# A two-layer hybrid denoising backbone on eight cores: an opening that follows the transfers, an output projection by halves inside an attention, and a last sub-layer in blocks of 512, 256 and 256

### What does this kernel compute?

```python
D_MODEL, D_FF, DEPTH, SEQ, DEC_SEQ, PAST_LEN = 1024, 2816, 2, 256, 1024, 512

def even_mixer(h, w_in, q_g, k_g, w_out, ctx_kv):        # layer 0
    f, q, k, v = jnp.split(h @ w_in, [512, 1024, 1152], axis=-1)
    q, k = rms_norm_head(q, q_g), rms_norm_head(k, k_g)  # 8 query heads, 2 key heads of 64
    if ctx_kv is None: attn = block_attention(q, k, v)
    else:   # latents: axial rope on q, k; the 512 cached context keys and values are appended
        attn = block_attention(rope(q), concat(rope(k), ctx_kv[0]), concat(v, ctx_kv[1]))
    return concatenate([fourier_mix(f), attn], axis=-1) @ w_out, k, v

def conv_mixer(h, w_in, conv_w, w_out):                  # layer 1
    bg, cg, xin = jnp.split(h @ w_in, 3, axis=-1)
    return (bg * conv3_centred(cg * xin, conv_w)) @ w_out

def conv_ffn(h, w_up, conv_w, w_down):
    a, g = jnp.split(conv3_centred(h @ w_up, conv_w), 2, axis=-1)
    return (jax.nn.silu(g) * a) @ w_down

# each layer l, for context (cond c_ctx) and latents (cond c):
sh1, sc1, g1, sh2, sc2, g2 = jnp.split(silu(cond) @ w_ada[l] + b_ada[l], 6)
x = layer_norm(ALPHA * x + g1 * mixer(x * (1 + sc1) + sh1), ln_g[l, 0], ln_b[l, 0])
x = layer_norm(ALPHA * x + g2 * conv_ffn(x * (1 + sc2) + sh2), ln_g[l, 1], ln_b[l, 1])
```

### Which lines change?

Three parts, made together.

1. Opening. The loads of the Fourier weights are put between those of `ada`, the context's chunks are modulated as soon as the slice that holds their scale is there, and the context's Fourier features are summed chunk by chunk in six banks while slices still come in. The latents' x comes after the weights and on GpSimd's queue, is modulated in tiles 2 and 3 of `qkv_pass`, and the latents' Fourier features are made two tiles at a time in tiles 4 to 7, through one bank. The load of the latents' cosine table and the places of the remaining `ada` slices move.
2. Latents' attention. The context's output projection is done for tokens 0 to 511 (units 1 to 38) and then for tokens 512 to 1023 (units 45 to 83), with weights that have a place of their own; each half has its own statistics and norm. The latents' output projection comes ahead of the context's feed-forward instead of after it, and the modulation of layer 1 is spread over all units.
3. Last sub-layer. Blocks of 512, 256 and 256 tokens; seven of the eight slices of `w_down` are loaded once, into memory that the context's finished activations leave, and the eighth into a slot. Its norm subtracts the mean ahead of the reciprocal root and multiplies after it.

```diff
...
-MOD_ACT = (2, 4, 7)
+MOD_ACT = (2, 5)
+MOD_ACT_1 = {1: 2, 4: 3}
+MOD_DVE_1 = {2: (0, 2), 3: (3, 5, 6, 7)}
+SCALE_IN = (2, 3, 3, 3, 4, 4, 4, 5)
+F1_AT = {4: (0, 1), 5: (2, 3), 6: (4, 5), 7: (6, 7)}
...
-    return [(0, 512), (512, 512)] if (l, h, which) == LAST else [(0, 1024)]
+    return [(0, 512), (512, 256), (768, 256)] if (l, h, which) == LAST else [(0, 1024)]
...
-    order = [(("ada", 0, s), ("ada", 0, s)) for s in range(6)]
-    order += [(("f", k), ("f", 1, 7)) for k in range(2)]
+    first = [(("ada", 0, s), ("ada", 0, s)) for s in range(6)]
+    f = [(("f", k), ("f", 1, 7)) for k in range(2)]
+    order = first[0:3] + f[0:1] + first[3:5] + f[1:2] + first[5:6]
     order += [(("qkv", k), ("qkv", 1, 7)) for k in range(2)]
     order += [(("ada", 0, s), ("ada", 0, s)) for s in range(6, 16)]
...
+        if (l, h, "ffn") == LAST:
+            return [(("dn", l, h, 7), ("pr", l, h, "ffn", 2, 7))]
+        return [(("dn", l, h, d), ("pr", l, h, "ffn", 0, d)) for d in range(8)]
...
-    order += out(0, 0)
     order += [(("ada", 1, s), ("ada", 1, s)) for s in range(16)]
-    order += up(0, 0) + out(0, 1) + down(0, 0) + up(0, 1) + down(0, 1)
+    order += out(0, 1) + up(0, 0) + down(0, 0) + up(0, 1) + down(0, 1)
...
-ADA_AT = {2: 6, 4: 7, 6: 8}
-ADA_AT.update({8 + i: 9 + i for i in range(7)})
+ADA_AT = {3: 6, 6: 7}
+ADA_AT.update({8 + i: 8 + i for i in range(8)})
...
-ADA1_AT = {6: 0, 14: 1, 22: 2, 30: 3, 38: 4, 46: 5, 52: 6, 56: 7, 60: 8, 62: 9, 64: 10, 68: 11, 72: 12, 74: 13, 78: 14,
-           85: 15}
+ADA1_AT = {12 * j + 4 + 4 * i: 2 * j + i for j in range(8) for i in range(2)}
+HALVES = ((1, 38), (45, 83))
...
+    span, done, g = {u: (0, 0, 0) for u in range(UNITS)}, {}, 0
+    for half, (u0, u1) in enumerate(HALVES):
+        end = 64 * half + 64
+        for u in range(u0, u1 + 1):
+            a = min(end, g + (4 if u % 12 == 0 else 0))
+            b = min(end, a + (4 if u % 12 == 0 else 2 * (u % 2)))
+            if u == u1:
+                b = end
+            span[u] = (g, a, b)
+            for n in range(g, b):
+                if n % 8 == 7:
+                    done[half, n % 64 // 8] = u
+            g = b
+    assert g == 128
...
+DOWN_AT = {9: 0, 10: 2, 11: 1, 12: 3, 14: 4, 16: 5, 18: 6}
...
+    xin1 = [xs_[1][:, c, :] for c in range(6)] + [rstd_sb, nmr_sb]
...
+    def down_at(d):
+
+        if d < 2:
+            return hh[0][:, :, :].rearrange("p c t -> p (c t)")[:, DFF * d:DFF * (d + 1)]
+        x0 = xs_[0][:, :, :].rearrange("p c t -> p (c t)").bitcast(BF16)
+        return x0[:, DFF * (d - 2):DFF * (d - 1)]
+
+    def wo_first(g):
+        return ACTR[:, 2048 * g:2048 * (g + 1)]
...
-        def f_pass(h):
-            for i in range(8):
-                b = i % 4
-                claim([b], ("fS", h, i))
+        def f_step(h, i, k, b):
+
+            pe.wait_ge("w", "f", k // 4)
+            pe.wait_ge("md", h, k)
+            w = wslot("f", k // 4)[:, 512 * (k % 4):512 * (k % 4) + 512]
+            ins = mm(bank(b), hh[h][:, k, i * 128:(i + 1) * 128], w, start=k == 0, stop=k == 7)
+            if k == 7:
+                ins.then_inc(*C.inc("pe_done", "f", h, i))
+
+        def f_tile(h, i, b):
+
+            claim([b], ("fS", h, i))
+            for k in range(8):
+                f_step(h, i, k, b)
+
+        def opening():
+
+            for i in range(6):
+                claim([i], ("fS", 0, i))
+            for s in range(6):
+                claim([6 + s % 2], ("modraw", 0, s))
+                ada_mms(0, s, bank(6 + s % 2)[:, 0:6], True)
                 for k in range(8):
-                    pe.wait_ge("w", "f", k // 4)
-                    pe.wait_ge("md", h, k)
-                    w = wslot("f", k // 4)[:, 512 * (k % 4):512 * (k % 4) + 512]
-                    ins = mm(bank(b), hh[h][:, k, i * 128:(i + 1) * 128], w, start=k == 0, stop=k == 7)
-                ins.then_inc(*C.inc("pe_done", "f", h, i))
+                    if SCALE_IN[k] == s:
+                        for i in range(6):
+                            f_step(0, i, k, i)
+            f_tile(0, 6, 6)
+            f_tile(0, 7, 7)
...
                     transposes((g - 2) // 8, (g - 2) % 8)
+                for n in F1_AT.get(g, ()):
+                    f_tile(1, n, 7)
...
         def output_part(g0, g1):
 
             for g in range(g0, g1):
-                d, t, kc = g // 16, g % 16 // 8, g % 8
+                t, d, kc = g // 64, g % 64 // 8, g % 8
                 if kc == 0:
-                    claim([6 + t], ("z" if t else "zh", 0, 0, "mix", 0, d))
+                    claim([6 + d % 2], ("z", 0, 0, "mix", 0, d) if t else ("zh", d))
...
-                ins = mm(bank(6 + t), w[:, w0 + 128 * kc:w0 + 128 * kc + 128], hh[0][:, kc, 512 * t:512 * t + 512],
-                         start=kc == 0, stop=kc == 7)
+                ins = mm(bank(6 + d % 2), w[:, w0 + 128 * kc:w0 + 128 * kc + 128],
+                         hh[0][:, kc, 512 * t:512 * t + 512], start=kc == 0, stop=kc == 7)
...
-            claim([6, 7], ("varh", t))
+            K = NORMS[0]
+            claim([6, 7], ("var",) + K if t else ("varh",))
             pe.wait_ge("cbf")
-            pe.wait_ge("zab", 0, 0, "mix", 0)
+            pe.wait_ge(*(("zab",) + K if t else ("zabh",)))
             mm(bank(6), onesD, zab[:, 512 * t:512 * t + 512], start=True, stop=True)
-            pe.wait_ge("sab", 0, 0, "mix", 0)
+            pe.wait_ge(*(("sab",) + K if t else ("sabh",)))
             ins = mm(bank(7), onesD, sab[:, 512 * t:512 * t + 512], start=True, stop=True)
-            ins.then_inc(*C.inc("pe_done", *(("st", 0, 0, "mix", 0) if t else ("sth",))))
+            ins.then_inc(*C.inc("pe_done", *(("st",) + K if t else ("sth",))))
...
                 if u % 12 == 0:
                     jb = u // 12
                     output_part(g0, g1)
-                    if 0 < jb < 6:
+                    if jb > 0:
                         turn_back(1, jb - 1)
                     output_part(g1, g2)
-                    claim([value_bank(jb), value_bank(jb) + 1], ("attn", 1, jb))
+                    claim([VALUES, VALUES + 1], ("attn", 1, jb))
...
                 if u in ADA1_AT:
-                    ada_mms(1, ADA1_AT[u], bank(value_bank(u // 12))[:, 300 + 6 * raw:306 + 6 * raw], False)
+                    ada_mms(1, ADA1_AT[u], bank(VALUES)[:, 300 + 6 * raw:306 + 6 * raw], False)
                     raw += 1
-                if u >= 72 and u % 12 == 3:
-                    turn_back(1, u // 12 - 1)
-                if u in (OUT_END + 5, OUT_END + 8):
-                    stats_half(0 if u == OUT_END + 5 else 1)
+                for t in range(2):
+                    if u == OUT_END[t] + 4:
+                        stats_half(t)
...
-        for s in range(6):
-            claim([s % 4], ("modraw", 0, s))
-            ada_mms(0, s, bank(s % 4)[:, 0:6], True)
-        f_pass(0)
-        f_pass(1)
+        opening()
         qkv_pass()
         attention_prompt()
         attention_sample()
+        project(0, 1, "mix", 8, 1)
         ffn_up(0, 0)
-        project(0, 1, "mix", 8, 1)
         project(0, 0, "ffn", NHC, 2)
         ffn_up(0, 1)
         project(0, 1, "ffn", NHC, 2)
...
+        def modulate(h, c, x):
+
+            act.wait_ge("x", h, c)
+            act.wait_ge("a1s", SCALE_IN[c])
+            activate(hh[h][:, c, :], x, AF.Identity, scale=dvs(0, h, A1S, c),
+                     bias=mod[:, 0, 2 * c + h:2 * c + h + 1]).then_inc(*C.inc("act_done", "md", h, c))
 
...
         def qkv_pass():
             for g in range(16):
                 h, i = divmod(g, 8)
-                if g == 0:
-                    for c in range(8):
-                        act.wait_ge("md", 1, c)
+                for c, at in MOD_ACT_1.items():
+                    if at == g:
+                        modulate(1, c, xin1[c])
                 qkv_tile(g)
...
-                             bank(6 + i % 2).rearrange("p (c s n) -> p c s n", s=2, n=128), AF.Copy).then_inc(
+                             bank(6).rearrange("p (c s n) -> p c s n", s=2, n=128), AF.Copy).then_inc(
                         *C.inc("act_done", "Gb", 0, i))
+                    for n in F1_AT.get(g, ()):
+                        f_copy(1, n, 7)
                 else:
                     activate(GS[:, i // 2, i % 2, :], bank(6), AF.Copy).then_inc(*C.inc("act_done", "Gb", 1, i))
...
+        def root_half(t):
+
+            K = NORMS[0]
+            rs = rstd_sb[:, 512 * t:512 * t + 512]
+            act.wait_ge(*(("var",) + K if t else ("varh",)))
+            act.wait_ge("eps")
+            activate(rs, rs, AF.Ln, bias=epsln[:, 0:1]).then_inc(*C.inc("act_done", "lnvarh", t))
+            act.wait_ge("lnvarh", t)
+            activate(rs, rs, AF.Exp, scale=-0.5).then_inc(*C.inc("act_done", "rstdh", t))
+
...
-                        cast(0, 0, "mix", 0, d)
-                root_first(u)
+                for t in range(2):
+                    for d in range(8):
```

(195 more changed lines are left out.)

242 lines of the change are left out of this document (115 added, 127 removed).

### What does the profiler show before the change?

One profiled execution on the slowest core, in us unless ns is written; L12 is line 12 of the kernel. 1 busy time (PEld: TensorE's weight loads), 2 busy tenths in 40 slices (PEclk: granted clock), 3 DMA queues, 4 the chain that ended last, 5 costly groups with the idle time before them and its releaser, 6 DMA issues.

```text
span 1546.6 us, 21824 instructions; the slowest of 8 cores (1541.8 to 1546.6 us)
## 1 busy us (share of the span) xinstructions
PE 1427.4 (92%) x8144; PEld 668.7 (43%) x8144; DVE 1044.5 (68%) x1078; ACT 656.7 (42%) x724; POOL 482.2 (31%) x379
## 2 busy tenths in 40 slices
PE   0577979899999999999999999999999999999994
PEld 0234544454444444444444444444444444444442
DVE  0126863377877777999723876977998525999547
ACT  0234478884444332555411433324555313444323
POOL 1013712212443623344422004004444322344431
PEclk9989999969999999999999999999999999999997
DMA  9965527796444543444544425434444533555693
GB/s 184 221 165 101 105 36 111 109 158 153 80 76 74 94 84 55 69 82 74 102 77 82 76 41 103 75 55 69 82 70 84 97 65 63 113 111 114 110 172 109
DMA packets 39767, 150.77 MB, mean 97 GB/s; under 512 B 5360, under 2 KB 7920, under 8 KB 39408
## 3 DMA queue, kind: packets, MB, share of 16 engines
q0 software_dynamic: 29584, 124.14, 47.5%
q1 hardware_dynamic: 10080, 25.24, 5.2%
HBM read 264.05 MB, written 9.44 MB: 177 GB/s over the span
## 4 chain that ended last, share of the span: by engine, by line
PE 84%; DVE 5%; DMA 3%; ACT 3%; SPq 3%; issue 2%; DVEq 0%; ACTq 0%
PE psall L376 84%; DMA x<-xT 3%; SPq L1642 3%; DVE convr L1051 2%; ACT x L805 1%; ACT convr L805 1%; DVE convr L1160 1%; DVE x L1051 1%; DVE convr L1060 0%; PE psall L664 0%; DVE x L1054 0%; DVE h L1060 0%; DVE actr L1051 0%; DVE x L1060 0%; DVE actr L1060 0%
## 5 line engine op out<-in xcount | busy, mean ns | idle before, releaser
L376 PE MATMUL psall<-h,slot 128*128 128x512 bf16 x3840 | 843.7, 380 | 1.7 <-DVE x L1054 1.7
L376 PEld LDWEIGHTS psall<-h,slot 128*128 128x128 bf16 x3840 | 373.4, 98 | 446.5 <-issue 6.8
L1054 DVE SCALAR_TENSOR_TENSOR convr<-psall,vec,convr 128x1023 f32<-128x1023 f32 (+1 forms) x352 | 447.1, 1279 | 70.1 <-ACT convr L805 51.1
L376 PE MATMUL psall<-actr,slot 128*128 128x512 bf16 x1664 | 360.8, 379 | 2.4 <-DVE x L1054 2.4
L805 ACT ACTIVATE convr<-psall,vec 128x1024 f32<-128x1024 f32 x176 | 196.1, 1114 | 296.5 <-POOL actr L1538 170.7
L376 PEld LDWEIGHTS psall<-actr,slot 128*128 128x128 bf16 x1664 | 162.7, 98 | 199.2 <-issue 3.4
L1054 DVE SCALAR_TENSOR_TENSOR x<-psall,dv,x 128x1024 f32<-128x1024 f32 (+1 forms) x80 | 85.1, 1068 | 210.6 <-PE psall L376 210.5
L1538 POOL TENSOR_TENSOR actr<-convr 128x1024 bf16<-128x1024 f32 x88 | 208.4, 2369 | 9.6 <-ACT convr L805 5.9
L805 ACT ACTIVATE convr<-x 128x1024 f32<-128x1024 f32 (+1 forms) x72 | 69.2, 962 | 275.7 <-DVE x L1054 267.4
L1529 POOL DMA_DIRECT2D slot<-w_up x88 | 50.9, 578 | 385.1 <-PE psall L376 378.8
L1051 DVE TENSOR_TENSOR x<-x,rstd 128x1024 f32<-128x1024 f32 (+1 forms) x144 | 168.0, 1173 | 3.6
(11 more groups left out here) (76 smaller groups left out, 661.9 us busy)
## 6 DMA issues: line engine op xcount, KB each, us to landing
slot<-w_up POOLq DMA_DIRECT2D x88, 512.0 KB, 5.2
slot<-w_down POOLq DMA_DIRECT2D x40, 704.0 KB, 7.1
slot<-w_ada POOLq DMA_DIRECT2D x32, 768.0 KB, 10.1
x<-xT SPq DMA_DIRECT2D x24, 512.0 KB, 29.9
slot<-w_conv POOLq DMA_DIRECT2D x16, 768.0 KB, 7.6
slot<-w_out POOLq DMA_DIRECT2D x16, 512.0 KB, 5.2
yT<-x SPq DMA_DIRECT2D x8, 512.0 KB, 2.7
yT<-x SPq DMA_DIRECT2D x16, 256.0 KB, 2.0
```

What stands on the lines that cost most here:

```text
L376: return pe.e.matmul(*a, **k)
L1054: return dve.e.scalar_tensor_tensor(out=out, in0=in0, scalar=scalar, in1=in1, op0=op0, op1=op1)
```

### How long did it take before?

| what | value |
|---|---|
| time, median of 3 (lowest to highest) | 1547.34 us (1547.16 to 1547.94) |
| the profiled execution: time; span of its slowest core | 1548.18 us; 1546.6 us |
| busy: TensorE, VectorE, ScalarE, GpSimd | 92%, 68%, 42%, 31% |
| TensorE busy by stretch: 0 to 60, 60 to 100, 100 to 200 us | 7.3, 31.9, 84.4 us |
| TensorE, ScalarE busy from 222 to 348 us (latents' attention) | 113.5, 107.1 of 126 us |
| TensorE granted clock: 222 to 300, 300 to 348 us | 0.98, 0.72 |
| TensorE busy from 360 to 500 us, and from 1440 to 1520 us | all of it |
| starts of a qkv tile's matmuls and of the next group (8 of 512 columns and 8 of 256) | 104.57, 107.17 us |
| waits of TensorE for `ada` loads in the opening | 45.3 us in 6 |

### What was expected?

Three stretches, the opening, the latents' attention and the end, were taken as not bound by a full TensorE, which has no gap in between. 1547.3 - 20 (opening) - 1 (attention) - 7 (end) = 1519 us, range 1507 to 1533 us.

### What happened to the run time?

The edit hardly moved the run time (+0.31%).

| | before | after |
|---|---|---|
| time, median | 1547.39 us | 1552.55 us |
| ratio to before, 95% interval | | 1.0031 (1.0019 to 1.0043) |
| span of the slowest core | 1546.6 us | 1551.1 us |

A forecast was written before the change was run, and what follows sets the result against it.

The forecast's parts named there:

- ScalarE has as much to do after; gain 0 to 2 us: Latents' attention: ScalarE, busy 107 of 126 us before, keeps as much work, so the change gains 0 to 2 us.
- Opening: Start of the kernel: reordered loads let qkv start 37 us earlier; after what is given back, net gain 20 us.
- The early qkv tiles: Opening: qkv, which started near 102 us, starts 37 us earlier because the latents' x lands near 80 us.
- The give-back: Opening: moved latent matmuls lengthen tiles 4 to 7 by 12 us; modulation in tiles 2 and 3 and later slices cost some 5.
- End: Last sub-layer: a shorter norm, less the cost of finer blocks, gives net 7 us.
- the norm: After the last projection: VectorE operations halve at 256 columns (5 us); early mean and smaller ScalarE steps save 3 us.
- the blocks: Last sub-layer: matmuls of 256 columns cost half of 512, so the blocks cost TensorE 1 us or so.
- The strongest way to the other side: Opening gives all back and VectorE falls behind in the 256-wide blocks: 1552 us; chance of slower 0.04.

### Why the prediction of 1519 us was wrong

The main cause of the slowdown is the second part, the output projection by halves in the latents' attention. With it undone and the other two parts kept, the kernel took 1533.73 us, 0.9903 of before (0.9888 to 0.9917) instead of 1.0031. Two mechanisms make up most of it, shown by taking each away. With both taken away the kernel took 0.9921 of before, 17 us less than the changed kernel; 1.6 us of these are not theirs (point 4).

1. **The step that failed most: "ScalarE has as much to do after; gain 0 to 2 us" in the attention.** ScalarE's busy time did stay, 111.7 us before and 111.9 us after on the slowest cores; its waiting did not. Sixteen squares of half chunks stand in ScalarE's order ahead of exponentials, and each needs a sum from VectorE, which itself stands behind copies of the attention's result and steps of the new norm. ScalarE's idle time ahead of squares went from 8.7 to 19.1 us on the slowest cores, and the attention from 129.5 to 133.3 us on the eight cores before to 135 to 142 us after. With the squares, and what follows from them, moved two units later that wait was 1.6 us, the attention 125.5 to 129.8 us, and the time 11 us less. Busy time was read where the order of the queue had to be read.

2. **A step that was missing: the latents' projection right behind the attention.** The forecast gave it no cost. VectorE has half a norm to finish there beside the projection's sums, so the stretch from the end of the attention to the second feed-forward grew by 8.6 us. With that norm cut to 8 of 512 columns the kernel took 8 us less, 5.6 us of it in this stretch (1.7 us more came from the clock in the last sub-layer, point 4). The other 3 us of the stretch are not isolated. With the norm cut, TensorE still waited 2.7 us there for VectorE's sums. The lower clock explains little of them: on the slowest cores it held for 8.6 us of this stretch after and for 6.8 us before.

3. **Opening: right in kind, mis-sized.** Forecast 20 us, measured 12.3 us. The early qkv tiles moved by 37 us, as forecast (tile 2 from 108.21 to 70.86 us). The give-back was 25 us instead of 17: tile 3 gave back 7 us (a modulation slice behind the latents' x in one queue, TensorE waiting to 82.98 us), the four tiles with the moved Fourier matmuls 15 us (12 forecast), and the later ones 3 us, behind a slice for which TensorE waited 3.95 us.

4. **End: the norm right, the blocks not.** The last norm shrank by 8.5 us, 8 us forecast. But the blocks cost 5.4 us, not 1. The matmuls are the small part: 110 of 256 columns took 12.01 us and 110 of 512 took 23.74 us from start to next start, which makes 0.4 us on 352. VectorE, still at the norm of the first block, is late with the sums: TensorE waits 0.4 us for those of the first block and 2.2 us for those of the second. The 22 matmuls after the longer wait took 4.23 us instead of 2.56 us, at the lower granted clock, 1.2 GHz: 1.7 us. The sums of a third block add 0.4 us. The 1.7 us do not come with such a wait each time: with the squares moved later and that norm cut, both at once, the wait was 2.15 to 2.21 us on the eight cores, and the 22 matmuls ran at 2.4 GHz on all of them.

5. **The strongest way to the other side that the forecast named was 1552 us: the opening gives all back and VectorE falls behind in the blocks of 256.** The time came out there by luck. Both were seen in part, as points 3 and 4 say, but the opening kept 12 us of its gain and the end 3 us; the attention and the projection took 20 us.

TensorE's clock is a smaller matter. It was at the lower level (1.2 GHz) for 27 to 41 us of the attention on the cores before; after, for 26 to 28 us on four cores and 43 us on four. So the kernel before had about as much of it, and at like amounts the attention still grew: 129.5 us with 27.3 us at the lower level before, 135.7 us with 25.6 us after. What the low clock costs by itself can only be estimated from the cores of one kernel: before, 41 us of it went with an attention that was 3.7 us longer than 27 us did; after, 43 us with 6 us more than 26 us did. The slowest core after had 12 us more of it than the slowest core before, worth 3 to 4 us of their 11.3 us by these differences, an estimate. Extra matmuls that nobody reads took the time at the lower level to 20 us on all cores and left the attention at 140 us and the time where it was, but they had a cost of their own; moving the squares shortened both, the low clock to 6 to 23 us. The page "TensorE: Matmul & The Clock Gate" of the Trainium skill, section "What's actually happening", says that the gate follows how busy TensorE has been recently. The slow 22 matmuls right behind a 2.19 us wait agree, and the same wait with fast matmuls behind it (point 4) shows that the wait alone does not settle it.

Forecast to result: 8 us less from the opening, some 21 us in the attention and behind it (1 us gain forecast, 19.9 us loss measured on the slowest cores), 4 us in the last sub-layer. From 1519 us that is 1552 us.

### What carries over to other kernels?

When side work goes into an engine that paces a stretch, place it so late that its input has long been there. In ScalarE's order a waiting square stopped all the exponentials behind it, 19.1 us in all, and that VectorE, which made the input, was busy for only 62.6 of 141.9 us said nothing of that. When a matmul stage is moved, cost it with the work that the other engines still owe at its new place. A gain by finer blocks at the end shrinks where VectorE does not finish one block's norm within the next block's matmuls: here 8.5 us became 3.1 us.

### What did the runs show of the hardware?

A VectorE operation with two operands in on-chip memory stood still beside a GpSimd sum: four 512-column steps took 2.88 us alone, three took 4.05 and 4.24 us where a GpSimd operation of 2.85 or 2.73 us ran. In each of these threes one step, begun while GpSimd was at work, took 2.66 or 2.84 us instead of 0.69 us and ended some 0.5 us after GpSimd did. The page "SBUF — State Buffer" of the Trainium skill, section "Who interferes with whom", states that such an operation contends with a GpSimd instruction that reads that memory; the trace agrees, with some 2 us lost each time.

In the profiled execution the cores, all with the same program, fell into groups in the attention, 135 to 136 us and 142 us, with 26 to 28 and 43 us at the lower clock; the time is that of the slowest, so it came from the second group.
